# Cache transfers of the sample attention, one sequence at a time

## The edit

Within the sample attention, the helper that issues a step's transfers now waits, before those of the sequences 1, 2 and 3, until the latent rows of the sequence before have landed. The loads of steps 0 to 2, issued in the block before, stay as they were. Order, size, destination and number of the transfers are the same, and between one step and the next no wait is added.

```diff
-def load_cache(k, pool, s):
+def load_cache(k, pool, s, paced=False):
 
     for b in range(4):
         c = (s % BUFS) * 4 + b
+        if paced and b >= 1:
+            pool.wait_ge(k.c_in[c - 1], 16 * (s // BUFS + 1))
         row = (4 * (s // LOADS) + b) * LOADS + s % LOADS
         at = bass.IndirectOffsetOnAxis(ap=k.idx[:, row:row + 1], axis=0)
         pool.indirect_dma_start(k.ckr[:, s % BUFS, b, :], None, k.kr_table, at).then_inc(k.c_inr[c], 16)
@@ -854,7 +856,7 @@
         def _(pool):
             for s in range(BUFS, STEPS):
                 pool.wait_ge(k.d_pv, 2 * (s - BUFS) + 2)
-                load_cache(k, pool, s)
+                load_cache(k, pool, s, paced=True)
```

## What the kernel has to compute

```python
def mla_attend(q_lat, q_rope, ckv, krope, q_pos, k_pos):
    scale = (QK_NOPE + QK_ROPE) ** -0.5
    def attend_block(ql, qr, qp):
        s = jnp.einsum('bthc,blc->bhtl', ql, ckv) + jnp.einsum('bthr,blr->bhtl', qr, krope)
        s = s.astype(jnp.float32) * scale
        s = jnp.where(qp[:, None] >= k_pos[None, :], s, -1e30)
        p = jax.nn.softmax(s, axis=-1).astype(ckv.dtype)
        return jnp.einsum('bhtl,blc->bthc', p, ckv)
...
for l in range(DEPTH):
    ...
    past_ckv = cache_ckv[l, page_table].reshape(bs, past_len, KV_LORA)
    past_kr = cache_krope[l, page_table].reshape(bs, past_len, QK_ROPE)
    xs, st_s = decoder_layer(xs, pos_s, past_ckv, past_kr, ...)
```

## Where the time went without the edit

| quantity | value |
|---|---|
| time, median of 3 runs (lowest to highest) | 2380.71 us (2377.41 to 2398.46) |
| time of the profiled execution | 2387.63 us |
| span of the profiled execution | 2385.9 us |
| TensorE matmul busy | 2079.9 us (87%) |
| VectorE busy | 687.6 us (29%) |
| ScalarE busy | 429.2 us (18%) |
| GpSimd busy | 404.6 us (17%) |
| TensorE busy, granted clock, DMA share, 340 to 360 us | 17.76 of 20 us, 1.00, 0.63 |
| TensorE busy, granted clock, DMA share, 360 to 380 us | 17.77 of 20 us, 1.00, 0.66 |
| TensorE busy, granted clock, DMA share, 420 to 440 us | 14.61 of 20 us, 0.72, 0.68 |
| idle time of GpSimd before L727, waiting for TensorE's L910, 300 to 420 us | 43.8 us in 5 waits, the longest 30.0 |

### One profiled run, no edit

One profiled execution on the slowest core, in us unless ns is written; L12 is line 12 of the kernel. 1 busy time (PEld: TensorE's weight loads), 2 busy tenths in 40 slices (PEclk: granted clock), 3 DMA queues, 4 the chain that ended last, 5 costly groups with the idle time before them and its releaser, 6 DMA issues. The chain is left out here.

```text
span 2385.9 us, 26446 instructions
## 1 busy us (share of the span) xinstructions
PE 2079.9 (87%) x10490; PEld 1400.3 (59%) x10490; DVE 687.6 (29%) x1413; ACT 429.2 (18%) x862; POOL 404.6 (17%) x401
## 2 busy tenths in 40 slices
PE   5999888899999889999269987879999996999981
PEld 4864566788885444444158555768888744444431
DVE  1863345011112411111528434531111133111114
ACT  0122433000000111111300233420000011111113
POOL 0022533000000011133400413510000000112324
PEclk8996799899999889999589868999999996999995
DMA  9012033322224238876380300532222243578743
GB/s 250 18 59 82 1 102 122 119 71 71 71 93 170 117 136 309 311 271 232 112 166 1 118 23 1 178 120 71 67 71 73 89 167 115 229 292 304 259 171 138
DMA packets 160302, 320.41 MB, mean 134 GB/s; under 512 B 54858, under 2 KB 116904, under 8 KB 141640
## 3 DMA queue, kind: packets, MB, share of 16 engines
q1 hardware_dynamic: 98910, 199.16, 24.2%
q0 software_dynamic: 34272, 114.61, 14.0%
q10 hardware_dynamic: 26986, 4.84, 1.4%
HBM read 316.01 MB, written 40.10 MB: 149 GB/s over the span
## 5 line engine op out<-in xcount | busy, mean ns | idle before, releaser
L1095 PE MATMUL ps<-xT,space 128*128 128x272 f32 x2048 | 484.5, 395 | 12.6 <-DMA space<-in_w_in 12.6
L1095 PEld LDWEIGHTS ps<-xT,space 128*128 128x128 f32 x2048 | 392.0, 192 | 94.4 <-issue 12.8
L1362 PE MATMUL ps<-space 128*128 128x512 f32 x768 | 343.8, 601 | 0.0
L353 PE MATMUL ps<-xT,space 128*128 128x272 f32 (+2 forms) x1024 | 241.0, 398 | 2.4 <-ACT space L303 2.4
L1362 PEld LDWEIGHTS ps<-space 128*128 128x128 f32 x768 | 144.7, 194 | 164.7 <-issue 164.7
L353 PEld LDWEIGHTS ps<-xT,space 128*128 128x128 f32 (+2 forms) x1024 | 188.4, 185 | 54.3 <-ACT space L303 3.3
L1386 PE MATMUL ps<-space 128*128 128x512 f32 x384 | 172.8, 593 | 1.8 <-DVE space L1603 1.8
L1108 PE MATMUL ps<-space 128*128 128x272 f32 x640 | 157.1, 392 | 0.0
L1138 DVE TENSOR_TENSOR space<-space,ps 128x544 f32<-128x544 f32 x48 | 34.6, 721 | 404.4 <-PE ps L1108 404.4
L1239 POOL DMA_DIRECT2D x_rows<-space x10 | 5.5, 551 | 853.0 <-DVE space L1496 853.0
L1597 DVE SCALAR_TENSOR_TENSOR space<-space,ps 128x256 f32<-128x256 f32 x48 | 31.9, 664 | 408.6 <-ACT space L1451 408.6
(11 more groups left out here) (322 smaller groups left out, 2120.2 us busy)
## 6 DMA issues: line engine op xcount, KB each, us to landing
space<-in_w_in SPq DMA_DIRECT2D x44, 1024.0 KB, 5.9
space<-in_exp_w_gate SPq DMA_DIRECT2D x32, 1024.0 KB, 4.8
space<-in_exp_w_up SPq DMA_DIRECT2D x32, 1024.0 KB, 7.8
space<-in_exp_w_down SPq DMA_DIRECT2D x32, 1024.0 KB, 10.9
space<-in_w_o SPq DMA_DIRECT2D x8, 1024.0 KB, 6.1
space<-y_rows SPq DMA_DIRECT2D x16, 512.0 KB, 7.3
space<-in_p_attn SPq DMA_DIRECT2D x8, 512.0 KB, 6.2
space<-x_rows SPq DMA_DIRECT2D x8, 512.0 KB, 7.6
```

The source lines that it names most:

```text
L353: t = nc.tensor.matmul(ps[0:m, 2 * (n % 4) + h, 0:HN], w[:, f, c * P:c * P + m], k.xT[:, f, h, :], start=(f == 0), stop=(f == KD - 1))
L1095: t = m.matmul(ps[:, 4 * (n % 2) + h, 0:HN], w[:, f, mi * P:(mi + 1) * P], k.xT[:, f, h, :], start=(f == 0), stop=(f == KD - 1))
L1362: i = m.matmul(ps[:, 6 + t % 2, :], k.xgT[:, t % 2, f, :], gu[:, f], start=(f == 0), stop=(f == KD - 1))
```

## Expected

Transfers were to bound the sample attention once the three buffers run dry: 2380.7 us before + 71 lost in two layers + 10 for the tails = 2462; predicted 2460 us, range 2435 to 2492.

## On the chip

The edit cost 2.5% of the run time.

The changed kernel takes 2445.02 us (median of 10 runs, 2437.22 to 2452.68), the kernel before 2383.48 us (median of 10, 2376.72 to 2398.46). The ratio is 1.025, 95% interval 1.0223 to 1.0278: slower by 61.5 us. The profiled execution took 2441.46 us, with a span of 2439.7 us. The time lies within the forecast range, 15 us under the forecast of 2460 us. The prediction started from 2380.7 us before, so it forecast a loss of 79 us where 61.5 were measured.

The account below looks back on a forecast made before the run.

Parts of the forecast that it names:

- the place and the sign: Sample attention: no transfer wait there now; three added waits in each of five steps make it slower (over 1%: chance 0.96).
- the paced step: GpSimd's step in the sample attention with the added waits: 3 x 6.25 + 2.5 = 21.2 us, against TensorE's 13.1.
- nothing gives it back: After the sample attention: the merge's weights are asked for only then, so the 71 us lost in two layers stay lost.
- the price of a sequence: Each waiting sequence in the sample attention: issue 1.25 us, landing of latent rows 4.7, wake about 0.3, together 6.25 us.
- the forecast 35 us a layer: End of the sample attention: last rows land at 436 us, where TensorE turns them at 401 before the change.
- the rows at the end of the chain: Fifth step of the sample attention: starts at 411.5 us, its last rows land 24.7 us later, at 436.
- the clock: TensorE in the sample attention, idle for 8 us of 21, will probably lose granted clock; 5 us a layer added for the tail.
- the tail behind the last landing: TensorE's work after the last rows land in the sample attention: 5 us added a layer, 10 in the sum.
- The 1.93 us: Time of 32 TensorE matmuls after a pause, against 1.08 us otherwise; taken as a sign of lost granted clock.
- The way to the other side: Sample attention: rows landing in 2.3 us, not 4.3, fit the paced step into 13.1 us; time stays 2381 (within 1%: chance 0.03).

## Afterwards

### Why the prediction was right in direction and range, and 15 us too high

**The main cause.** In the sample attention GpSimd issues eight cache transfers a step. Waiting for the latent rows of each neighbour stretches its step from 9.7 us of issues to 19.75 us, while TensorE works a step off in 13.1. Three buffers cannot hide a supply that is slower than the use in every step, so TensorE waits 4.3 to 5.8 us at each of the four steps that follow the first one loaded within the stage, 42 us in the two layers with the shorter waits of that first one, and runs part of the time at a lower clock. The stretch from GpSimd's first issue within the stage to the merge's first matmul grows by 27.5 and 28.9 us, 56.4 in sum. The median time grew by 61.5 us (2383.5 to 2445.0); the ten executions of either kernel lie 22 and 15 us apart, which leaves room for the 5 us between the two figures. What shows the cause: with one of the three waits the kernel took 2386.1 us, with two 2417.1, with three waits for the quicker rotary rows 2385.1, against 2388.2 for the kernel before on the same chip. With TensorE's new waits filled with idle work, which brought its clock back, it took 2446.7.

**Right: the place and the sign.** I said that nothing in this stage waited for a transfer, that the paced step would exceed TensorE's 13.1 us, and that the buffers would run dry. The trace after has the new wait of TensorE on its line of rotary transposes, 20.9 us in layer 1, and steps of GpSimd released by their own issue and no longer by TensorE.

**Right: nothing gives it back.** I said that the merge asks for its weights only after the stage. Its first weights held TensorE up for 6.05 us before and 5.92 after (6.51 and 5.99 in layer 2), so the whole delay is passed on.

**Too high: the price of a sequence.** I took 6.25 us: an issue of 1.25, 4.7 to land, 0.3 to wake. The steps show 5.75, (19.75 - 2.5) / 3. I had read the landing off a trace in which a step's transfers went out every 1.25 us, so that about four were under way at once (an estimate, 5.0 / 1.25), 5.0 us by the median, and gone down to 4.7; one that has the queues nearly to itself needs 4.2 in this stage. Over the four steps that is 4 x 1.45 = 5.8 us a layer, and 1.8 us more in the last step: I let its latent rows land 24.7 us after the step began, and they landed after 22.9. That is the whole miss of the forecast 35 us a layer. The Trainium skill, page "DMA: Bandwidth & Descriptors", section "Anatomy of one DMA — SWDGE (gpsimd) path", gives a fit of 2.0 us plus the bytes over 436 GB/s, an estimate of 3.2 us for 512 KB. The trace has 4.2, and the measurement decides. That page puts most of the fixed part in the completion; no run here shows where it lies. That landing does not go by the bytes alone the trace does show: the rotary rows, a quarter of the bytes, still took 2.8 us to land against 4.2 (medians from 320 to 440 us).

**Right: the rows at the end of the chain.** I let the last step end TensorE's wait with its latent rows and compared with their use at 401 us, 74.3 us after the first issue within the stage. The trace names other rows: TensorE stops earlier in its program, at the last sequence's rotary rows, in use 20.0 us after the step began (400.96 to 420.97). But the latent rows of that sequence were issued at 419.54 and landed 4.3 us later, at 423.8, when TensorE, slowed, was through with the other three: its weight loads waited 0.2 us for them; in the run with the filled waits it had to stop for them a second time, 0.4 us. By either rows the sum comes out nearly the same: 4 x 19.75 + 22.9 - 74.3 = 27.6 us by the latent rows, 4 x 19.75 + 20.0 - 72.4 = 26.6 by the rotary rows (72.4 us after the first issue, at 399.1, TensorE had just used them before the change); 27.5 was measured.

**Too high: the clock.** I added 5 us a layer for the tail behind the last landing. The granted clock did fall to 0.84, and the 16 transposes behind each long wait took 3.87 us, where before the change two groups of eight took 1.04 and 1.09. But while a stage is fed too slowly, a slower TensorE only shortens its own next wait. The tail took 19.8 us against 19.2. The merge's first 32 weight matmuls went quicker in layer 1, 9.01 us against 10.52, and slower in layer 2, 10.47 against 9.22, so they decide nothing. With the waits filled with idle work the clock was 0.96 to 0.99 over the stretch and the kernel still took 2446.7 us, its stretches 1.2 and 1.5 us shorter. The 1.93 us that I had read as the effect of a pause was no good sign either: in layer 2 of the same trace the same 32 matmuls after the same pause took 1.08. The Trainium skill, page "TensorE: Matmul & The Clock Gate", section "HAM oscillation — how this bites in real kernels", describes such a fall of the clock in every turn of a loop that waits for transfers, and counts the slowed matmuls as lost time. The fall is in this trace; the loss hardly is. TensorE's busy time was 9.3 us higher in the stretch of layer 1, but filling the waits gave back only 1.2.

**The way to the other side.** I said that no loss would need rows landing in 2.3 us in place of 4.3. It left out the 0.3 us to wake, which would have made it 2.0. More than that, it set the bar too strictly, because it left out what the buffers hold in hand. Before the change the last rotary rows landed at 391.7 us (386.8 + 4.9), with TensorE using them at 399, 7 us in hand; with one wait the steps took 14.0 to 14.6 us, and with three waits for the rotary rows 14.4 in the mean, and neither lost anything that the times show. Over the four steps 1 to 1.5 us a step are free.

**Luck.** There was little of it. The two terms that were too high, 7.6 us a layer for the transfers and about 4 for the clock, err the same way, so the forecast loss of 79 us was almost a third over the measured 61.5, and the time still fell 10 us inside the range.

### What to carry to other kernels

Compare the time of one step of supply with one step of use, wait included: a wait on the issuing engine is free as long as the supply stays the shorter, or exceeds the use by no more than the buffers hold in hand; beyond that it costs the excess in every step. When several transfers of one engine are made to follow each other's landing, count the latency once per transfer: here it was 3.25 us of idle time on top of 2.5 us of issue. And where a stage is bound by its transfers, as this one, test before adding a lower granted clock and a higher busy time of TensorE to the price of the wait: here they were signs of it.

### What the runs showed of the hardware

- Latent gathers of 512 KB landed after 5.0 us by the median when a transfer went out every 1.25 us, after 4.9 with one wait a step, and after 4.2 when each followed the landing of the one before. So waiting less often makes each wait longer: a waiting sequence took 6.5 us in the mean with one wait a step (5.65 to 7.1), 5.75 with three.
- One pause of TensorE of 4 to 6 us a step, some 20 us apart, went with a granted clock of 0.84 in the stage. 32 transposes of an identity matrix a step (3.66 us) in that pause brought it back to 1.00 in most of it, though not everywhere: 0.91 from 360 to 380 us, 0.96 over layer 2.
- Wake-up of GpSimd from a landing was quick: an estimate from the median landing of 4.2 us after the issue of the latent rows leaves 0.2 to 0.3 us in a sequence of 5.7 (1.25 + 4.2 + 0.25).
